# Identity products in TensorE's waits at the stage changes of a two-block model

## The diff under test

A helper writes the product of the identity with itself into a PSUM bank, a given number of times. Nothing reads what it writes, and no semaphore is raised. It is called at eleven places in TensorE's stream, with 4 to 15 products, 83 in all. At the FFN it stands behind an added wait, and at the end of the second block's mixer one wait moves ahead of it.

```diff
--- before.py
+++ after.py
@@ -646,6 +646,11 @@
             ada_in_slot[i] += 16
             ada_arrived.append(ada_in_slot[i])
 
+        def keep_going(pe, out, count):
+
+            for _ in range(count):
+                T.matmul(out[:, 0:P], ident, ident, start=True, stop=True)
+
         def ada_load(sp, slots, n):
 
             i = (n % ROUND) % len(slots)
@@ -735,6 +740,7 @@
                     for j in range(CT):
                         t = T.transpose(bank[i][0:n, j * P:j * P + P], vT[:, j, i * P:i * P + n], ident)
                     pe_s.on(t)
+                keep_going(pe, bank[5], 5)
 
             @block.vector
             def _(dve):
@@ -924,6 +930,7 @@
             def _(pe):
                 for t in range(IN_ATTENTION, IN_ATTENTION + 5):
                     side_tile(pe, t)
+                keep_going(pe, bank[0], 11)
                 pe.wait_ge(act_s.sem, act_s.value - 1)
                 for m in range(CT):
                     pe_s.on(T.matmul(bank[m][:, 0:T1], wa_up[0:64, m * P:m * P + P], sh[0:64, 8, :], start=True, stop=True))
@@ -1107,6 +1114,7 @@
                             mm = T.matmul(bank[g][half, q * CH:q * CH + CH], O[half, m_of(g, 2 * q + par), 0:CH], ident[half, half],
                                           start=True, stop=True)
                     pe_s.on(mm)
+                keep_going(pe, bank[7], 7)
 
             @block.scalar
             def _(act):
@@ -1661,6 +1669,8 @@
                 if m == 0:
                     pe.wait_ge(s_hacc.sem, s_hacc.count(KD - 1))
                     s_hsum.on(T.matmul(bank[7][:, 0:T2], ones, squares, start=True, stop=True))
+            pe.wait_ge(s_hid.sem, s_hid.count(2 * (n_in - 3)))
+            keep_going(pe, bank[2 * ((n_in - 4) % 4)], 7)
             pe.wait_ge(s_hid.sem, s_hid.count(2 * n_in))
             for r in range(n_in, n_in + n_out):
                 pe.wait_ge(s_rest.sem, r + 1)
@@ -1685,6 +1695,7 @@
                 pe.wait_ge(s_sq2.sem, s_sq2.count(m + 1))
                 mm = T.matmul(bank[0][:, 0:T2], ones, squares2[:, m, :], start=False, stop=(m == KD - 1))
             s_sum2.on(mm)
+            keep_going(pe, bank[6], 15)
 
         @block.scalar
         def _(act):
@@ -2649,8 +2660,9 @@
                     if t < 6:
                         late_gate_steps(pe, 3)
                 pe.wait_ge(s_far.sem, s_far.count(4))
+                pe.wait_ge(s_latec.sem, 8)
+                keep_going(pe, bank[4], 8)
                 pe.wait_ge(s_acc.sem, 8)
-                pe.wait_ge(s_latec.sem, 8)
                 for h in range(GH):
                     o = (h % 2) * T2
                     T.matmul(bank[6 + h // 2][:, o:o + P], itok[:, 2 * h, :], acc[:, 2 * h, :], start=True, stop=True)
@@ -2658,6 +2670,7 @@
                     mm = T.matmul(bank[6 + h // 2][:, o + P:o + T2], itok[:, 2 * h + 1, :], acc[:, 2 * h + 1, :], start=False, stop=True)
                 s_a.on(mm)
                 ada_turn(pe, ada_w3, 2, bank[0])
+                keep_going(pe, bank[4], 4)
 
             @block.scalar
             def _(act):
@@ -2863,6 +2876,7 @@
                 T.matmul(bank[0][:, 0:T2], ones, squares3[:, 0, :], start=True, stop=False)
                 pe.wait_ge(s_sq3.sem, s_sq3.count(KD))
                 s_sum3.on(T.matmul(bank[0][:, 0:T2], ones, squares3[:, KD - 1, :], start=False, stop=True))
+                keep_going(pe, bank[1], 11)
 
         def shared_hi(act, n):
             act.wait_ge(raw_ready[n].sem, arrived[n])
@@ -3088,6 +3102,10 @@
                             at = (d % 2) * T2 + j * P
                             t = T.transpose(bank[GOT_BANK[q]][:, at:at + P], by_row[:, j, :, d], ident)
                     t.then_inc(s_got.sem, 1)
+                    if i == 0 and q == 1:
+                        keep_going(pe, bank[6], 6)
+                    if i == 0 and q == 3:
+                        keep_going(pe, bank[6], 5)
 
                 def single_in(i):
                     n = 4 + 6 * i + 2
@@ -3168,6 +3186,7 @@
                     mm.then_inc(done.sem, 1)
 
                 pe.wait_ge(small_in.sem, small_in.value)
+                keep_going(pe, bank[6], 4)
                 for k in range(KD):
                     pe.wait_ge(s_hbs.sem, s_hbs.count(k + 1))
                     for c in range(2):
```

## What the kernel has to compute

```python
# block 1
xn = rms_norm(h, norm_mix);  proj = xn @ w_in
y_sb = stick_breaking_attention(q_sb, k_sb, v_sb)          # 8 heads of 64
y_rw = rwkv7_recurrence(r, decay, k, v, kk, a)             # in chunks of 64, an inverse per chunk
y_rw = (group_norm_heads(y_rw) + bonus) * g
merged = sigmoid(gate_sb) * (y_sb @ w_sb_out) + sigmoid(gate_rw) * (y_rw @ w_rw_out)
h = h + merged @ w_out
h = h + (silu(hn @ w_gate) * (hn @ w_up)) @ w_ffn_out      # hidden 2816
x = rms_norm(h, norm_final)
# block 2
x = x + g1 * token_mixer(rms_norm(x) * (1 + sc1) + sh1)    # gated delta rule and HGRN2, then w_out
xt = rms_norm(x) * (1 + sc2) + sh2
scores = sigmoid(xt @ w_router)                            # 64 experts, 8 per token
x = x + g2 * (sum over experts (silu(xt @ w_gate) * (xt @ w_up) * gate) @ w_down + shared(xt))
return rms_norm(x, final_norm_w)
```

## Baseline

| | before |
|---|---|
| median time | 1552.0 us (1550.53 to 1555.08, 3 runs) |
| the profiled execution's own time | 1557.62 us |
| its span | 1555.9 us |
| TensorE busy | 1460.8 us (94%) |
| VectorE busy | 936.0 us (60%) |
| ScalarE busy | 660.6 us (42%) |
| mean granted TensorE clock | 0.962 |
| HBM traffic | 225 GB/s over the span |

### Profiler output for the unedited kernel

The page is one execution under the profiler, slowest core; times in us unless marked ns, Lnnn a source line. Parts: engine busy times, 40 slices in busy tenths (PEclk is TensorE's granted clock), DMA queues, the critical chain, the costliest instruction groups (busy, mean ns, idle before and its releaser), DMA issues. The chain is left out here.

```text
span 1555.9 us, 30368 instructions
## 1 busy us (share of the span) xinstructions
PE 1460.8 (94%) x12537; PEld 1214.8 (78%) x12537; DVE 936.0 (60%) x1479; ACT 660.6 (42%) x943; POOL 146.3 (9%) x254
## 2 busy tenths in 40 slices
PE   6999989999999989978889999999999999999996
PEld 5987778789999989866678677777777777777773
DVE  5653666366775458635676566666655656666654
ACT  4333522345444446614564244444444343444442
POOL 8000000001000001001121111011101111110100
PEclk9999999999999999967989999999999999999998
DMA  7454120254644657434625699988888888899883
GB/s 265 140 203 161 34 94 4 74 198 163 217 163 170 175 107 173 149 111 156 205 68 222 261 342 349 351 336 336 329 319 328 340 321 333 342 353 349 324 348 138
DMA packets 115850, 351.98 MB, mean 226 GB/s; under 512 B 9689, under 2 KB 35504, under 8 KB 99328
## 3 DMA queue, kind: packets, MB, share of 16 engines
q1 hardware_dynamic: 105536, 317.85, 56.9%
q0 software_dynamic: 8064, 26.88, 5.6%
q10 hardware_dynamic: 2112, 5.31, 1.0%
HBM read 346.73 MB, written 3.28 MB: 225 GB/s over the span
## 5 line engine op out<-in xcount | busy, mean ns | idle before, releaser
L3392 DVE TENSOR_TENSOR weights_lo<-raw_weights,weights_hi 128x2048 fp32r<-128x2048 f32 x97 | 219.3, 2288 | 76.1 <-ACT weights_hi L3276 76.1
L3276 ACT ACTIVATE weights_hi<-raw_weights 128x2048 fp32r<-128x2048 f32 x97 | 181.8, 1911 | 19.5 <-DMA raw_weights<-in_w_gate 17.2
L3050 PE MATMUL bank<-x_hi,weights_hi 128*128 128x256 f32 x544 | 155.6, 286 | 0.1
L3051 PE MATMUL bank<-x_lo,weights_hi 128*128 128x256 f32 x544 | 155.1, 285 | 0.0
L3052 PE MATMUL bank<-x_hi,weights_lo 128*128 128x256 f32 x544 | 155.1, 285 | 0.0
L371 PE MATMUL bank<-in_x_hi,in_w_hi 128*128 128x272 f32 (+2 forms) x392 | 115.4, 294 | 3.5 <-DVE in_w_lo L320 3.5
L371 PE MATMUL bank<-in_x_hi,in_w_lo 128*128 128x272 f32 (+2 forms) x392 | 113.8, 290 | 0.0
L371 PE MATMUL bank<-in_x_lo,in_w_hi 128*128 128x272 f32 (+2 forms) x392 | 113.5, 289 | 0.0
L3135 PE MATMUL bank<-raw_weights,gathered_pair 128*64 128x512 f32 x512 | 113.4, 595 | 0.0
L1439 DVE TENSOR_TENSOR ffn_weights_lo<-weight_ring,ffn_weights_hi 128x2048 fp32r<-128x2048 f32 x33 | 75.5, 2292 | 53.4 <-ACT ffn_weights_hi L1434 53.4
L3050 PEld LDWEIGHTS bank<-x_hi,weights_hi 128*128 128x128 f32 x544 | 105.6, 194 | 2.0 <-issue 0.8
(11 more groups left out here) (685 smaller groups left out, 3534.1 us busy)
## 6 DMA issues: line engine op xcount, KB each, us to landing
raw_weights<-in_w_gate SPq DMA_DIRECT2D x64, 1024.0 KB, 9.0
raw_weights<-in_w_up SPq DMA_DIRECT2D x64, 1024.0 KB, 9.1
raw_weights<-in_w_down SPq DMA_DIRECT2D x64, 1024.0 KB, 8.3
weight_ring<-in_w_in SPq DMA_DIRECT2D x17, 2048.0 KB, 9.7
weight_ring<-in_w_ffn_in SPq DMA_DIRECT2D x22, 1024.0 KB, 6.3
mixer_memory<-in_w_ada SPq DMA_DIRECT2D x84, 256.0 KB, 3.9
weight_ring<-in_w_ffn_out SPq DMA_DIRECT2D x5, 2048.0 KB, 7.8
weight_ring<-in_w_out SPq DMA_DIRECT2D x4, 2048.0 KB, 7.6
```

The lines of the kernel that those rows point to most:

```text
L3050: T.matmul(out_, hi[:, d, cut], x_hi[:, d, :], start=(d == 0), stop=False)
L3051: T.matmul(out_, hi[:, d, cut], x_lo[:, d, :], start=False, stop=False)
L3276: S.activation(w_hi[:, n % 4, :], raw_w[:, k % RAW, :], ACT.Copy).then_inc(s_hi.sem, 1)
L3392: V.tensor_tensor(w_lo[:, n % 4, :], raw_w[:, k % RAW, :], w_hi[:, n % 4, :].bitcast(F32), ALU.subtract).then_inc(s_lo.sem, 1)
```

## Expected

It took TensorE, busy 94% of the span, to set the order nearly everywhere, with its granted clock losing 26.6 us at the places acted on. Place gains of 18 us, kept as about 15 us, gave 1537 us, range 1529 to 1546.

## Timing with the edit

Change in run time: -0.87%.

The changed kernel takes 1538.37 us (median of 5, 1536.2 to 1541.05) against 1552.0 us; the ratio is 0.9913, 95% interval [0.9891, 0.9934]. In a second comparison 10 executions of it took 1545.24 us against 1556.29 us: ratio 0.9923 [0.990, 0.9947]. So 11 to 14 us are won by the medians, 0.8% to 0.9% by the ratios.

What follows compares the result with a forecast made beforehand.

Steps and rivals of the forecast that it cites:

- A product costs 0.22 us and fits the waits: All fills: 128-column products, 18 us in all, stand where TensorE waits and delay the path by perhaps 1 us.
- Of 26.6 us of clock lost at the eight places with fills some 15 us come back: All filled places: 18 us named by place, about 15 us kept since the clock may still fall in gaps.
- Attention 3 us: First block's attention, half-speed scores beside a nearly full VectorE at 110 to 118 us: 3 us won.
- preparation 2.5 us: Preparation in the first block, 11 products in TensorE's 2.94 us wait for ScalarE: 2.5 us won.
- FFN 1.5 us: FFN of the first block: a faster clock wins 1.5 us.
- norm 1 us: Norm after the first block's FFN: a faster clock wins 1 us.
- first gather 2.5 us: First products on the gathered tokens, behind the router: a faster clock wins 2.5 us.
- Router 2.5 us: Router's logits, run slowly at 810 to 817 us while ScalarE and VectorE still prepare operands: 2.5 us won.
- Inverse 2.5 us: Inverse in the first block's mixer: a faster clock wins 2.5 us.
- End of the second mixer 2.5 us: End of the second block's mixer: a faster clock wins 2.5 us.
- strongest way to no gain: Any filled wait: fills end early, the clock falls later, products delay work in shorter waits: 1556 us; slower 0.03.
- The 22 us of clock lost between 660 and 740 us stay: Stretch at 660 to 740 us: its 22 us of lost clock are not touched by the change.

Runs made afterwards that it cites:

- the later fills alone: Only the fills from the end of the second block's mixer on, added to the kernel before: 1551.27 us against 1555.25 us, ratio 0.9979 [0.996, 0.9997].

## Afterwards

### Why the prediction came out as it did

The main cause of the gain is TensorE's granted clock. Over all executions its mean rises from 0.967 or 0.968 to 0.981 and 0.984; as (1 - clock) x span the time lost to it falls from about 50 us to 29 us and 25 us. That is 21 to 25 us of clock, and 11 to 14 us of time come back. It is shown by place: the router's logits take 6.71 to 7.06 us at half clock in the four traces without the fills ahead of them and 3.79 us in the four with them, and the first gathered products stop losing 2.3 us. It is seen within one kernel too: of ten executions of the changed one the fastest, 1538.27 us, has a mean clock of 0.987, and the slowest, 1552.11 us, one of 0.976.

The prediction was 1537 us, with the measured 1538.37 us near it; its sum held, but several of its terms did not. The gains that it named place by place come to 18 us; averaged over the traces the same places give 11 us. It had taken off 3 us beforehand, because the clock may still fall in gaps that the fills leave; behind the fills it did fall at the second mixer's end in three of three traces and at the attention in two of five. That it came within 1.4 us is partly luck, since ten more executions gave 11 us instead of 13.6 us.

- *A product costs 0.22 us and fits the waits.* Held at the preparation: 11 took 2.62 us, 0.24 us each, and left 0.49 us of a wait of 2.94 us.
- *Of 26.6 us of clock lost at the eight places with fills some 15 us come back, since VectorE and ScalarE bound part of the slow stretches.* Held as a whole: 11 to 14 us of time for 21 to 25 us of clock. The Trainium skill, "TensorE: Matmul & The Clock Gate", Terms, puts the penalty at the throttled time x (1 - K/N), that is, the clock loss one for one: by that the traces of before and after, (1 - 0.962) x 1555.9 us and (1 - 0.986) x 1536.5 us, would differ by 37.6 us. They differ by 19.4 us, so the traces do not agree with it as a price in time; it is an upper bound here.
- *Attention 3 us, preparation 2.5 us, FFN 1.5 us, norm 1 us, first gather 2.5 us.* Near: the averages over traces with and without them differ by 2.6, 2.5, 1.7, 1.3 and 2.3 us, those of the attention and the norm not clear of the scatter between traces.
- *Router 2.5 us.* Too small: 4.4 us up to the router's counts. I took ScalarE and VectorE, which prepare the logits' operands, as the limit. ScalarE did start on the scores only 0.55 us sooner after the norm's sum (11.57 us for 12.12 us). But TensorE itself was the later one: behind the logits come dense products and transposes ahead of the counts; all of them had run late, and the dense products in part at half clock (6.91 us up to the transposes, 5.83 us now). In the three traces with fills at the router and in the first block the time stays won up to the first gathered products. With the later fills alone it is gone there, as TensorE waits 4.41 us for VectorE's weights.
- *Inverse 2.5 us.* Failed: nothing. The 0.83 of clock there came from a single trace; a second trace of the same kernel has 1.00 in that stretch. From the chunk scores, a stage ahead of the inverse, to the FFN the kernels with fills even take 2.4 us more, and the clock falls there now: at the chunk scores in 4 of 5 traces with the fills and in none of 3 without, where TensorE, earlier at the end of the stage, waits 2.65 us instead of 0.73 us, and between 330 and 370 us it loses 3.4 to 5.1 us instead of at most 1.7 us. Why it falls at the second place is open.
- *End of the second mixer 2.5 us.* Failed: nothing. Without these two fills the change still gains 10.0 us (ratio 0.9939 [0.992, 0.9959]), and from the second mixer's HGRN2 far blocks to the third norm the traces take 69.7 us without and 69.9 us with them. The faster sum of squares ends in a longer wait for VectorE's weights, 2.55 us for 0.95 us, and the clock falls behind the fills in all three traces that have them. This is what the prediction named as its strongest way to no gain: the clock falls all the same, only later.
- *The 22 us of clock lost between 660 and 740 us stay.* Not in the first pair of traces: there the second block's 32-wide inverse was passed in 59.11 us instead of 68.89 us, and this made half of the difference of the two spans. It is not the change's: the kernel before, taken again, passes it in 60.31 us, and the changed one, taken again, in 62.6 us.

What stays open is why the parts do not add up. The fills of the first block alone made no clear difference (ratios 0.9999 and 0.9983, and both intervals take in 1), the later ones alone won 4.0 us, together less than the 11 to 14 us of the whole. In clock they nearly add up: the loss, (1 - clock) x span averaged over the executions, falls by some 9 and 12 us with the first block's fills (two runs of ten executions), by 7 us with the later ones and by 21 to 25 us with all. So what the halves lack is less the clock than the time that it gives back. For the later fills alone one trace shows where it went, the wait of 4.41 us behind the router. For the first block the traces put 5.6 us into it (562.6 us without, 557.0 us with its fills, attention to 32-wide inverse), but 3.8 us into the two with these fills alone (559.0 and 558.7 us) and 6.8 us into the three with later fills too (555.5 to 556.1 us), though the code up to there is the same. Either the fills help each other, or the traces and the executions sample different luck; the runs do not separate the two.

### What to carry to other kernels

Where TensorE waits a few microseconds at a stage change and its next work is slow in the trace, unread products in the wait can hold the clock; estimate their length from one row of the trace and keep them shorter than the wait. Ask of each place who is late behind it: where the next step is TensorE's own chain (the router here, 4.4 us) the clock pays as far as that chain goes, and where another engine hands over operands (the mixer's end, or the weights behind the router in one trace) it turns into a wait. And take a second trace before trusting a slow stretch as a property of the kernel.

### What was unexpected

The same kernel loses its clock in different places from one execution to the next. The unchanged one took 1546.69 to 1562.52 us in the 15 executions of one comparison, at mean clocks of 0.962 to 0.972. Its first two traces both ran at half clock at the attention, the preparation, the FFN, the router and the gather, but only the first did at the first inverse, and at 680 to 720 us the first read 0.50 and 0.65, the second 0.51 and 0.89.

The clock also falls without a long wait right ahead. Two windows of 20 us of the kernel before, ahead of the 32-wide inverse and at its start:

```profile
640.00:660.00 20.00, 19.46 (x129) 18.14 (x128) 11.46 (x31) 8.71 (x18) 0.52 (x1) 0.91 0.54 184
660.00:680.00 20.00, 15.90 (x534) 12.84 (x536) 10.10 (x32) 3.35 (x9) 0.96 (x1) 0.83 0.26 82
```

In the first TensorE is busy for 19.46 of 20 us, and still the clock is at 0.91: it fell at 642 us, and in the 8 us ahead of that TensorE had stood for 0.8 us in all, with a wait of 2.19 us before these. In the second, among the 32x32 products, it is busy for 15.90 us at 0.83. No fill of this change stands there.

The Trainium skill, "TensorE: Matmul & The Clock Gate", What's actually happening, says that the watch over TensorE's activity runs freely and is not reset when a kernel starts. Two traces of one kernel that differ this way agree with it; that it is the cause, no run here shows.
